# TensorE sums every V row of a tile from the start of a second block, not only beside its attention steps

## What was changed

`crowded` is set right after the mark that begins the second block, and no longer just before the loop of attention steps; it is cleared behind that loop, as before. While it is set, `peers` gives every row to TensorE. So the rows that are planned beside the final norm of the first block, the norm of the second, its transposes, its five projections and its compression are summed by TensorE and not by VectorE. For half 1 (`second(1, False)`) no gathers are left, and nothing changes.

```diff
@@ -350,6 +350,7 @@
                 yield from steps
 
         yield 0, "mark", ("s2", h)
+        self.crowded = True
         gap = 2.6 if lean else 0
         if h:
             yield from self.enter(1, 0)
@@ -385,7 +386,6 @@
         gap = 2.6 if lean else 0
         other = {1: ("gmlp_norm", h, 0), 2: ("gmlp_norm", h, 1), 4: ("gmlp", h, 0), 5: ("gmlp", h, 1),
                  16: ("conv_out", h, 0), 17: ("conv_out", h, 1), 18: ("y_sq", h, 1), 19: ("y_sq", h, 2)}
-        self.crowded = True
         for step in self.phase(True, ((9.5, "nsa", h, i) for i in range(20))):
             self.norming = lean and step[3] >= 18
             yield step
```

## What the kernel has to compute

```python
ue = peer_u[experts]
ve = peer_v[experts]
act = jax.nn.gelu(jnp.einsum('td,thkd->thk', hc, ue).astype(jnp.float32), approximate=False)
return jnp.einsum('thk,thkd->td', (g * act).astype(ve.dtype), ve)
```

## Baseline

| what | before |
|---|---|
| median of 3 runs | 2861.14 us (2860.09 to 2868.27) |
| span of the profiled execution, first to last instruction | 2852.8 us |
| TensorE busy | 2403.3 us (84%) |
| VectorE busy | 1733.2 us (61%) |
| ScalarE busy | 1149.0 us (40%) |
| GpSimd busy | 668.2 us (23%) |
| bytes moved, mean rate | 838.77 MB, 294 GB/s |
| VectorE dot products (line 2131) | 512, 1218 ns each |
| VectorE adds of V rows (line 2108) | 304, 1282 ns each |
| mean granted TensorE clock | 0.910 |

### Profiler output for the unedited kernel

The page is one execution under the profiler, slowest core; times in us unless marked ns, Lnnn a source line. Parts: engine busy times, 40 slices in busy tenths (PEclk is TensorE's granted clock), DMA queues, the critical chain, the costliest instruction groups (busy, mean ns, idle before and its releaser), DMA issues.

```text
span 2852.8 us, 31562 instructions
## 1 busy us (share of the span) xinstructions
PE 2403.3 (84%) x11066; PEld 1647.9 (58%) x11066; DVE 1733.2 (61%) x4217; ACT 1149.0 (40%) x2840; POOL 668.2 (23%) x569
## 2 busy tenths in 40 slices
PE   8999999888987759779948578677975699998999
PEld 7886656765763327537616434353864276665884
DVE  2101311589797878677899988777989517412330
ACT  2101311342534854354342578545555415422210
POOL 0000000122243434332233444544323101100110
PEclk9999999999998869999969578888998699999999
DMA  6655344799999999999899989999999653443443
GB/s 205 195 150 169 90 147 132 257 382 355 357 379 418 418 402 404 418 390 405 342 342 388 390 347 421 411 419 415 417 417 419 265 162 118 136 138 108 151 155 125
DMA packets 161262, 838.77 MB, mean 294 GB/s; under 512 B 17432, under 2 KB 21928, under 8 KB 95312
## 3 DMA queue, kind: packets, MB, share of 16 engines
q0 software_dynamic: 73728, 536.90, 46.4%
q1 hardware_dynamic: 82752, 287.75, 29.3%
q10 hardware_dynamic: 4624, 12.11, 1.2%
HBM read 828.27 MB, written 8.41 MB: 293 GB/s over the span
## 4 chain that ended last, share of the span: by engine, by line
PE 35%; DVE 18%; DMA 12%; ACT 10%; issue 4%; POOL 1%; ACTq 0%; DVEq 0%; SPq 0%
PE ps L964 14%; DMA BIG<-in_uv,BIG 11%; PE ps L1207 5%; DVE BIG L2131 5%; DVE X L2108 5%; PE ps L984 3%; PE ps L985 3%; PE ps L1234 3%; PE ps L965 2%; ACT L1572 2%; PE ps L1178 1%; DVE BIG L2039 1%; PE ps L1157 1%; DVE BIG L2036 1%; POOL BIG L2350 1%
## 5 line engine op out<-in xcount | busy, mean ns | idle before, releaser
L2350 POOL DMA_INDIRECT BIG<-in_uv,BIG x512 | 624.9, 1221 | 1600.1 <-DVE X L2108 593.7
L964 PE MATMUL ps<-BIG,RING 128*128 128x256 f32 x3472 | 810.7, 386 | 21.4 <-DVE BIG L1854 7.4
L964 PEld LDWEIGHTS ps<-BIG,RING 128*128 128x128 f32 x3472 | 665.1, 193 | 155.6 <-issue 26.0
L2131 DVE CUSTOM_DVE_ANT_0 BIG<-BIG 128x1024 f32<-128x1024 f32 x512 | 620.3, 1218 | 107.7 <-DMA BIG<-in_uv,BIG 106.1
L2108 DVE SCALAR_TENSOR_TENSOR X<-BIG,small,X 128x1024 f32<-128x1024 f32 x304 | 389.7, 1282 | 48.7 <-ACT small L1576 48.5
L1572 ACT ACTIVATE small<-small 128x1 f32<-128x1 f32 x512 | 102.4, 200 | 578.7 <-DVE small L2131 577.3
L964 PE MATMUL ps<-WK,RING 128*128 128x256 f32 x1232 | 288.4, 386 | 25.7 <-DVE BIG L1887 23.8
L964 PEld LDWEIGHTS ps<-WK,RING 128*128 128x128 f32 x1232 | 236.1, 193 | 67.5 <-DVE BIG L1887 33.0
L984 PE MATMUL ps<-RING,BIG 128*128 128x512 f32 (+1 forms) x448 | 225.0, 584 | 8.2 <-DVE BIG L1866 4.4
L1234 PE MATMUL ps<-BIG 64*64 64x512 f32 x832 | 141.3, 777 | 101.9 <-ACT BIG L1584 97.9
L985 PE MATMUL ps<-RING,BIG 128*128 128x512 f32 (+1 forms) x448 | 223.5, 580 | 0.0
(11 more groups left out here) (284 smaller groups left out, 2878.7 us busy)
## 6 DMA issues: line engine op xcount, KB each, us to landing
RING<-in_w_up SPq DMA_DIRECT2D x88, 512.0 KB, 6.6
RING<-in_w_down SPq DMA_DIRECT2D x66, 512.0 KB, 3.8
RING<-in_w_pq SPq DMA_DIRECT2D x32, 512.0 KB, 7.0
RING<-in_w_cc SPq DMA_DIRECT2D x16, 512.0 KB, 8.6
RING<-in_w_cx SPq DMA_DIRECT2D x16, 512.0 KB, 4.2
RING<-in_w_cb SPq DMA_DIRECT2D x16, 512.0 KB, 5.2
RING<-in_w_cv SPq DMA_DIRECT2D x16, 512.0 KB, 4.3
RING<-in_w_gc SPq DMA_DIRECT2D x16, 512.0 KB, 4.7
```

The lines of the kernel that those rows point to most:

```text
L964: e.matmul(ps[:, 0:256], W[:, j, :], src[:, j, 0:256], start=j == 0, stop=False)
L2131: e.tensor_tensor_reduce(out=u, in0=HF[:, t % 2, :], in1=u, scale=1.0, scalar=0.0, op0=ALU.mult, op1=ALU.add, accum_out=dots[:, k % 8:k % ...
L2350: e.indirect_dma_start(out=slot[i], out_offset=None, in_=I["uv"], in_offset=bass.IndirectOffsetOnAxis(ap=IDX[:, t, c:c + 1], axis=0)).then ...
```

## Measured

The kernel needs nearly the same time, 0.20% more.

| what | before | after |
|---|---|---|
| median of 20 runs each | 2861.82 us (2850.43 to 2868.27) | 2867.30 us (2860.20 to 2872.43) |
| ratio, 95% interval | | 1.0020 (1.0012 to 1.0028) |
| span of the profiled execution | 2852.8 us | 2862.4 us |
| TensorE busy | 2403.3 us | 2446.3 us |
| VectorE busy | 1733.2 us | 1684.7 us |

The kernel became slower by 5.5 us, 0.2%. The change moved 42 rows: 6 planned beside the two norms, 36 beside the transposes, the projections and the compression.

A forecast was written before the change was run, and what follows sets the result against it. The prediction took VectorE as the limit from 1450 to 1600 us, and bounded the gain by 16 us if transfers set the stretch and 5 if TensorE did. It took 9 us, between the two: 2852 us, range 2841 to 2869.

The forecast's parts named there:

- the stretch: From the end of tile 1's sum to the second block's attention steps, about 1455 to 1600 us, where the change acts.
- VectorE limits this stretch, and the change relieves it: From 1450 to 1600 us VectorE is busy 145.4 of 150 us; 39 adds leave it, some 50 us.
- TensorE can take the rows: From 1450 to 1600 us TensorE, busy 94 of 150 us, takes 51 us more at 1.31 us a row.
- at least 5 us of gain if TensorE set the stretch: Lower bound of the gain: TensorE's 94 + 51 = 145 us in the 150 us window leave only 5.
- If the transfers set the stretch: Upper bound of the gain: transfers at 418 GB/s from 1450 to 1600 us save 16 us; 9 us taken.
- The norm chain gets shorter: VectorE's norm chain, which TensorE waits for before 1500 us, gets shorter as well; no size given.
- What is won lasts: After the stretch transfers run at 418 GB/s, the last gathers at 421, so gathers set the end and the gain stays.
- The way to a slower kernel: Beside projections, adds awaiting gates hold up TensorE: 145 + 17 is 162 us, 12 longer, 2873 us; slower by over 0.3%: 0.17.

## Looking back

### Why the prediction was wrong

(A row is one gather of a U and a V row, numbered from 0 to 511 over the four tiles; it lands in one of 8 slots, which is free again once the V row, times its gate, is summed. The dense chain here is norm, transposes, projections, compression in two passes, attention steps.) The forecast was 2852 us, 9 us faster; the kernel took 2867.3 us against 2861.8, 5.5 us slower. That lies inside the stated range of 2841 to 2869 us, but the other way than forecast. **The main cause: TensorE took VectorE's place as the limit of the stretch.** Behind the transposes it had 29 us of waits before the change; 36 of the 42 moved rows fall there, at about 1.0 us each where the clock is full, and with them it is busy without a gap from 1496 to 1627 us, 131.3 us from the first transpose to the first attention step where it had been 128.4. Gathers wait for slots as long as before, 91.2 us for TensorE's sums instead of 90.1 us for VectorE's adds. With only every second one of these rows on TensorE the kernel took 0.9995 of the time before (0.9984 to 1.0005), against 1.0020 (1.0012 to 1.0028) with all, and in its trace TensorE has 7.4 us of waits in this stretch again.

Point by point:

- *VectorE limits this stretch, and the change relieves it.* Right. It fell from 145 to 108 us busy of 150 (44.63 + 31.48 + 31.73), and beside the norms the rows came 9.2 us ahead of the kernel before.
- *TensorE can take the rows: 94 us of work plus 51 make 145 of 150.* **This step failed.** The price of a row, 1.31 us, was even too high: the 42 rows added 48.1 us, 1.15 each. But the budget was one sum over 150 us, and its free time did not lie where the rows do. Of its 56 free us 35 lay before 1500 us, around the norms, beside which only 6 rows are planned. Beside the projections, where 27 rows are planned, TensorE had no gap but 0.8 us ahead of them; the other 28 us lay at the compression, with 8 rows. (The stretch also ends at the first attention step, 1617.0 us, and not at about 1600.) Counted from the transposes on, 36 rows met 29 us, and where the forecast took at least 5 us of gain if TensorE set the stretch, that part became 2.9 us longer. The work has to be summed from one wait of the dense chain to the next, not over the whole stretch.
- *If the transfers set the stretch, 16 us are won; taken, 9.* They did not set it: they ran at 327 GB/s from 1500 to 1550 us, against 364 over the same part of the dense work before. With TensorE's work on these rows cut to a quarter of the columns and the 8 rows beside the compression left on VectorE, the kernel did become faster, 0.9985 (0.9976 to 0.9995), 3.8 us by the medians. So with both costs taken away there is a gain, but less than half of what was forecast.
- *The norm chain gets shorter as VectorE is relieved.* It did not: the first transpose came 24.7 us after the first dot product of tile 2, and 25.0 us before.
- *What is won lasts, as the gathers set the rest.* Right in this trace, and it holds for what is lost as well: the 4.5 us by which the rows were late at row 330 were still 3.3 us at the last row, some 540 us on.
- *The way to a slower kernel: a sum holds up TensorE's dense work while it waits for its gate.* This had the right engine and the right direction, though not its 12 us. But behind the transposes no such wait is in the trace; it was throughput, and the other way round: dense work held up the sums. While TensorE runs one of the two passes of the compression, 10 and 12 us long, no row is summed, and GpSimd waits 10.60 and 11.62 us for a slot. With narrow sums (128 of 512 columns) the rows led the kernel before by 8.1 us going into the passes and by 0.3 us after them; with the 8 rows of the passes on VectorE too, a lead of 4.0 us stayed 4.0.

What stays open is how much each of the two costs, TensorE's time for the rows and the wait behind a pass. With narrow sums alone the kernel took 1.0002 (0.9987 to 1.0017), with the 8 rows beside the compression put back on VectorE alone 1.0016 (1.0006 to 1.0027); both intervals overlap that of the change, and only the two edits together, or half the rows, are clear of it. The leads by row come from one profiled execution of each kernel. A third cost is not excluded as a share: TensorE's sums stand one gather later in the list. With VectorE's own adds delayed so, in the kernel before, the time was 1.0012 (1.0001 to 1.0022), which overlaps the change. The main cause it cannot be, as the kernel with narrow sums and 8 rows put back still summed 34 rows one gather later and was faster than before.

### What to carry to other kernels

When work is moved from a full engine to one with free time, sum the target's work between two waits of its own chain, not over a long window: 29 us of gaps, 28 of them in one place, do not hold 36 rows of 1 us, whatever the average says. A buffer that an in-order engine has to give back stays taken while that engine is in any long block, here 10 to 12 us, so work that frees buffers should not be planned next to such a block. Where two engines can do the same work and both come near their limit, a split is worth a try before moving all: here every second row took 0.9995 of the time before, level with it, and all rows 1.0020.

### What the runs showed of the hardware

- One product of 64 by 64 with 512 columns costs TensorE as much as the four that make a row: 1.07 against 1.09 us. Leaving out three of four saved nothing; taking three quarters of the columns off all four brought it to 0.45 us. The Trainium skill, "TensorE: Matmul & The Clock Gate", Part 3 (Packing small matmuls), says that matmuls on different tiles of the array overlap, so that a pack takes about as long as one of them; this trace agrees, with these two numbers.
- TensorE lost its full clock without a gap in its work. In the changed kernel it is busy 20.00 of 20 us in each window from 1500 to 1620 us; its granted clock is 1.00 through the projections and 0.65 over the two passes of small products behind them (64 by 64, with 1 or 15 columns; 1593.2 to 1620.6 us).
- Fewer products went with a lower clock. With one product of four in the moved rows TensorE was as busy, but the granted clock over the two passes was 0.54 (1588.1 to 1621.8 us), and they took 33.7 us instead of 27.4. That kernel took 1.0041 (1.0028 to 1.0054) of the time before, the change 1.0020 (1.0012 to 1.0028); that the clock made this difference is not shown apart.
- The two levels of the clock can be seen in the same 128 products of the compression (line 1099): 3.84 us at 1593 us in the changed kernel, right behind projections at 1.00; 6.99 us at 1590 us in the kernel before, behind a wait of 3.3 us, in a window at 0.50:

```profile
1589.79 6.99 PE L1099 MATMUL ps<-cols,RING 64*64 64x1 f32 x128 [3.32 <-ACT BIG L1432]
```
